# Attention in an encoder kernel: dividing by the softmax sum after the weighted sum instead of before it

**Profiler page.** The page is one execution under the profiler, slowest core; times in us unless marked ns, Lnnn a source line. Parts: engine busy times, 40 slices in busy tenths (PEclk is TensorE's granted clock), DMA queues, the critical chain, the costliest instruction groups (busy, mean ns, idle before and its releaser), DMA issues.

```text
span 918.9 us, 12112 instructions
## 1 busy us (share of the span) xinstructions
PE 913.3 (99%) x4358; PEld 752.9 (82%) x4358; DVE 524.8 (57%) x631; ACT 441.5 (48%) x524; POOL 54.0 (6%) x112
## 2 busy tenths in 40 slices
PE   9999999999999999999999999999999999999998
PEld 7888888887788888888888888888877888888886
DVE  6645554577967445455476445454689574554542
ACT  7544443467846345345264443453787373543530
POOL 2300000111100000000010000000210100000000
PEclk9999999999999999999999999999999999999999
DMA  8999999843264664654456645645431675564531
GB/s 291 267 208 257 167 232 234 221 138 138 93 224 157 227 216 137 223 188 158 160 198 207 236 155 185 226 145 183 138 138 48 228 232 180 183 221 159 184 122 46
DMA packets 119581, 168.86 MB, mean 184 GB/s; under 512 B 5948, under 2 KB 98424, under 8 KB 119544
## 3 DMA queue, kind: packets, MB, share of 16 engines
q1 hardware_dynamic: 117536, 163.47, 52.4%
q0 software_dynamic: 1504, 4.73, 7.5%
q10 hardware_dynamic: 504, 0.16, 0.1%
HBM read 165.19 MB, written 3.14 MB: 183 GB/s over the span
## 4 chain that ended last, share of the span: by engine, by line
PE 95%; DVE 4%; DMA 0%; issue 0%; ACT 0%; SPq 0%; DVEq 0%
PE U L994 19%; PE U L997 18%; PE U L995 18%; PE C L994 6%; PE C L997 6%; PE C L995 6%; PE D L994 5%; PE D L997 5%; PE D L995 5%; PE TR L1049 2%; PE TR L1132 1%; DVE sc L853 1%; PE TR L1032 1%; DVE w_lo L686 1%; PE D L1164 1%; DVE sc L890 0%
## 5 line engine op out<-in xcount | busy, mean ns | idle before, releaser
L686 DVE TENSOR_TENSOR w_lo<-raw,w_hi 128x2048 fp32r<-128x2048 f32 x150 | 340.4, 2289 | 114.3 <-ACT w_hi L461 113.9
L994 PE MATMUL U<-w_hi,xT_hi 128*128 128x512 f32 (+1 forms) x784 | 307.8, 393 | 0.3 <-DVE xT_lo L747 0.3
L461 ACT ACTIVATE w_hi<-raw 128x2048 fp32r<-128x2048 f32 x150 | 283.7, 1918 | 47.4 <-DMA raw<-in_ffn_w_in_dram 30.1
L997 PE MATMUL U<-w_hi,xT_lo 128*128 128x512 f32 (+1 forms) x784 | 302.5, 386 | 0.0
L995 PE MATMUL U<-w_lo,xT_hi 128*128 128x512 f32 (+1 forms) x784 | 301.8, 385 | 0.0
L997 PEld LDWEIGHTS U<-w_hi,xT_lo 128*128 128x128 f32 x784 | 147.2, 188 | 30.4
L994 PEld LDWEIGHTS U<-w_hi,xT_hi 128*128 128x128 f32 x784 | 147.4, 188 | 28.7 <-DVE xT_lo L747 0.5
L995 PEld LDWEIGHTS U<-w_lo,xT_hi 128*128 128x128 f32 x784 | 147.5, 188 | 27.9
L487 ACT ACTIVATE hT_hi<-TR 128x256 fp32r<-128x256 f32 x88 | 29.4, 382 | 244.8 <-PE TR L1049 244.8
L708 DVE TENSOR_TENSOR hT_lo<-TR,hT_hi 128x256 fp32r<-128x256 f32 x88 | 33.5, 419 | 169.1 <-ACT hT_hi L487 169.1
L483 ACT ACTIVATE small<-U,inv 128x256 f32<-128x256 f32 x88 | 41.8, 475 | 115.0 <-PE D L997 78.1
(11 more groups left out here) (121 smaller groups left out, 709.4 us busy)
## 6 DMA issues: line engine op xcount, KB each, us to landing
raw<-in_ffn_w_in_dram SPq DMA_DIRECT2D x168, 512.0 KB, 4.8
raw<-in_ffn_w_out_dram SPq DMA_DIRECT2D x88, 512.0 KB, 5.3
raw<-in_w_mix_in_dram SPq DMA_DIRECT2D x28, 512.0 KB, 4.7
raw<-in_w_mix_out_dram SPq DMA_DIRECT2D x16, 512.0 KB, 3.8
raw<-in_ffn_w_in_dram SPq DMA_DIRECT2D x16, 256.0 KB, 4.5
bias_rows<-brow POOLq DMA_DIRECT2D x8, 255.5 KB, 11.3
bias<-bias_rows POOLq DMA_DIRECT2D x8, 192.0 KB, 6.0
xs<-in_x_dram SPq DMA_DIRECT2D x2, 512.0 KB, 5.0
```

Source lines behind the costliest of these rows:

```text
L461: act.activation(w_hi[:, p % SLOTS, :], raw[:, p % RAW, :], ACT.Copy).then_inc(hi_ready, 1)
L686: dve.tensor_tensor(w_lo[:, p % SLOTS, :], raw[:, p % RAW, :], w_hi[:, p % SLOTS, :].bitcast(F32), ALU.subtract).then_inc(lo_ready, 1)
L994: pe.matmul(out_, x_hi, w_hi[:, slot, c], start=start, stop=False)
L997: last = pe.matmul(out_, x_lo, w_hi[:, slot, c], start=False, stop=stop)
```

**Starting point.**

| what | value |
|---|---|
| median of three runs | 921.09 us |
| the profiled execution's own time | 920.75 us |
| its span in the trace | 918.9 us |
| busy: TensorE matmul, weight load | 913.3 us (99%), 752.9 us (82%) |
| busy: VectorE, ScalarE, GpSimd | 524.8 us (57%), 441.5 us (48%), 54.0 us (6%) |
| chain that ended last | TensorE 95%, VectorE 4% |
| granted TensorE clock | 9 tenths or more in every one of 40 slices |

**Computes.**

```python
m = jnp.maximum(jnp.max(s, axis=-1, keepdims=True), sink_l)
p = jnp.exp(s - m)
p = p / (jnp.sum(p, axis=-1, keepdims=True) + jnp.exp(sink_l - m))
o = jnp.einsum('bnhgqk,bnkhd->bnqhgd', p.astype(vw.dtype), vw)
...
x = x + jnp.concatenate([out_a, out_b], axis=-1) @ w_mix_out[l]
```

**Modification.** The probabilities are transposed undivided. `weighted` takes the transposed probabilities as the stationary operand and the values as the moving one, so that PV holds heads side by side for each position. VectorE multiplies PV by the reciprocal sum of each head in one instruction for a whole tile (`attended`) and writes it to a new buffer `o`; TensorE transposes `o` in a new fill for each tile (`o0`, `o1`), and the two engines split that. `normalise`, `take_o` and `take_o_lo` are gone. The weight splits and some other calls in the programs of ScalarE and VectorE stand in another order, and the bias rows share the memory of `o`.

```diff
-FILLS = ["ws", "k0", "k1", "q0", "q1", "p0a", "p0b", "p1a", "p1b", "p2a", "p2b", "p3a", "p3b", "a0", "a1"]
+FILLS = ["ws", "k0", "k1", "q0", "q1", "p0a", "p0b", "p1a", "p1b", "p2a", "p2b", "o0", "p3a", "p3b", "a0", "o1", "a1"]
...
# ScalarE
                 squares_v(L, 1)
+                split(L, POS_OUT)
                 exps(L, 2)
                 evacuate(L, "p1a", pT[:, 0, :])
-                split(L, POS_OUT)
+                split(L, POS_OUT + 1)
                 exps(L, 3)
                 evacuate(L, "p2a", pT[:, 0, :])
-                take_o(L, 0)
                 take(L, "U0", qs[:, 0, :], ACT.Gelu_apprx_tanh, MIX_A)
-                split(L, POS_OUT + 1)
+                evacuate(L, "o0", xT_hi[:, 4:8, 0:P])
                 evacuate(L, "p3a", pT[:, 0, :])
+                split(L, POS_OUT + 2)
                 take(L, "U1", qs[:, 1, :], ACT.Gelu_apprx_tanh, MIX_A)
-                split(L, POS_OUT + 2)
-                take_o(L, 1)
                 evacuate(L, "a0", xT_hi[:, 0:4, 0:P])
+                evacuate(L, "o1", xT_hi[:, 4:8, P:2 * P])
...
# VectorE
-            def normalise(L, r):
-
-                t, half = divmod(r, 2)
-                c = t * NH + 4 * half
-                cs = slice(c, c + 4)
-                dve.wait_ge(probs_ready, L * 4 + (r + 1))
+            def attended(L, t):
+
+                cs = slice(t * NH, (t + 1) * NH)
+                dve.wait_ge(probs_ready, L * 4 + (2 * t + 2))
                 step(dve.tensor_tensor(dtot[:, cs], den[:, cs], esink[:, cs], ALU.add))
                 step(dve.reciprocal(rden[:, cs], dtot[:, cs]))
-                for i in range(4):
-                    last = dve.tensor_scalar(sc[:, r % 2, i, :], sc[:, r % 2, i, :], rden[:, c + i:c + i + 1], None,
-                                             ALU.mult)
-                last.then_inc(probs_normed, 1)
...
+                dve.wait_ge(pv_ready, L * 4 + (2 * t + 2))
+                dve.tensor_tensor(o[:, :].rearrange("p (h d) -> p h d", h=NH),
+                                  PV[:, :].rearrange("p (h d) -> p h d", h=NH),
+                                  rden[:, cs].unsqueeze(2).to_broadcast([P, NH, HD]), ALU.mult).then_inc(o_done, 1)
...
-                normalise(L, 0)
+                split(L, POS_U + 1)
                 biased(L, 1)
-                split(L, POS_U + 1)
+                sum_of(L, "V0", 20, NG, P)
                 evacuate(L, "p0b", pT[:, 1, :])
-                sum_of(L, "V0", 20, NG, P)
+                scale_v(L, 0)
                 biased(L, 2)
-                normalise(L, 1)
-                scale_v(L, 0)
+                sum_of(L, "V1", 24, NG, P)
                 evacuate(L, "p1b", pT[:, 1, :])
-                sum_of(L, "V1", 24, NG, P)
+                scale_v(L, 1)
+                split(L, POS_OUT)
                 biased(L, 3)
-                normalise(L, 2)
-                scale_v(L, 1)
-                normalise(L, 3)
+                attended(L, 0)
                 evacuate(L, "p2b", pT[:, 1, :])
-                take_o_lo(L, 0)
-                split(L, POS_OUT)
+                split(L, POS_OUT + 1)
                 gated(L, 0)
+                evacuate(L, "o0", xT_lo[:, 4:8, 0:P], xT_hi[:, 4:8, 0:P])
                 evacuate(L, "p3b", pT[:, 1, :])
-                split(L, POS_OUT + 1)
+                split(L, POS_OUT + 2)
+                evacuate(L, "a0", xT_lo[:, 0:4, 0:P], xT_hi[:, 0:4, 0:P])
+                attended(L, 1)
                 gated(L, 1)
-                take_o_lo(L, 1)
-                evacuate(L, "a0", xT_lo[:, 0:4, 0:P], xT_hi[:, 0:4, 0:P])
-                split(L, POS_OUT + 2)
+                evacuate(L, "o1", xT_lo[:, 4:8, P:2 * P], xT_hi[:, 4:8, P:2 * P])
...
# TensorE
             def probs_T(L, r):
-                pe.wait_ge(probs_normed, L * 4 + (r + 1))
+                pe.wait_ge(probs_ready, L * 4 + (r + 1))
...
-                for b in range(2):
-                    for i in range(2):
-                        c = (i * 2 + b) * P
-                        last = pe.matmul(PV[i * HD:(i + 1) * HD, half * S:(half + 1) * S],
-                                         kv[:, b, (2 + half) * HD:(3 + half) * HD], pT[:, :, c:c + P],
-                                         start=(b == 0), stop=(b == 1))
+                for i in range(4):
+                    hh = 4 * half + i
+                    for b in range(2):
+                        c = ((i % 2) * 2 + b) * P
+                        last = pe.matmul(PV[:, hh * HD:(hh + 1) * HD], pT[:, i // 2, c:c + P],
+                                         kv[:, b, (2 + half) * HD:(3 + half) * HD], start=(b == 0), stop=(b == 1))
...
                 project(L, POS_U, 1, 0, U[0][:, :], MIX_A)
+                pe.wait_ge(o_done, L * 2 + 1)
+                fill(L, "o0", [o[:, i * P:(i + 1) * P] for i in range(4)])
                 weighted(L, 2)
                 probs_T(L, 3)
...
                 mix_out_of(L, 0, 0)
+                pe.wait_ge(o_done, L * 2 + 2)
+                fill(L, "o1", [o[:, i * P:(i + 1) * P] for i in range(4)])
                 mix_out_of(L, 1, 0)
```

More of the change, by code:

```diff
@@ L77, in runs_of_buckets @@
     return [(int(rel[a]), int(rel[z - 1]) + 1, int(b[a])) for a, z in zip(cuts, cuts[1:])]
-FILLS = ["ws", "k0", "k1", "q0", "q1", "p0a", "p0b", "p1a", "p1b", "p2a", "p2b", "p3a", "p3b", "a0", "a1"]
+FILLS = ["ws", "k0", "k1", "q0", "q1", "p0a", "p0b", "p1a", "p1b", "p2a", "p2b", "o0", "p3a", "p3b", "a0", "o1", "a1"]
 BY_ACT = [n for n in FILLS if not n.endswith("b")]
-BY_DVE = [n for n in FILLS if n.endswith("b") or n[0] in "kqa"]
+BY_DVE = [n for n in FILLS if n.endswith("b") or n[0] in "kqoa"]
 PROJ = ["KV", "Q", "V", "U"]
@@ L145, in encoder @@
         wsT = sb("wsT", [P, NG * P])
+        o = sb("o", [P, NH * HD])
         sq = sb("sq", [P, MIX_A])
@@ L169, in encoder @@
         rb = sb("rb", [NH, N_BUCKETS])
-        brow = sb("brow", [NH, RELS])[:, :]
+        brow = o[0:NH, 0:RELS]
         U = [bank("U0"), bank("U1")]
@@ L229, in encoder @@
         pv_ready = sem("pv_ready")
-        probs_normed = sem("probs_normed")
-        o_hi_done = sem("o_hi_done")
-        o_lo_done = sem("o_lo_done")
+        o_done = sem("o_done")
         sg_ready = sem("sg_ready")
@@ L588, in evacuate @@
                 act.activation(dst, src, ACT.Copy, scale=scale).then_inc(tr_act, 1)
[L590 to L594, removed]
             def exps(L, r):
@@ L1158, in weighted @@
                 pe.wait_ge(tr_dve, n_of(L, BY_DVE, f"p{r}b"))
-                if r == 2:
-                    pe.wait_ge(o_lo_done, L * 2 + 1)
-                for b in range(2):
-                    for i in range(2):
-                        c = (i * 2 + b) * P
-                        last = pe.matmul(PV[i * HD:(i + 1) * HD, half * S:(half + 1) * S],
-                                         kv[:, b, (2 + half) * HD:(3 + half) * HD], pT[:, :, c:c + P],
-                                         start=(b == 0), stop=(b == 1))
+                for i in range(4):
[4 more added lines that the diff above has]
+                                         kv[:, b, (2 + half) * HD:(3 + half) * HD], start=(b == 0), stop=(b == 1))
                 last.then_inc(pv_ready, 1)
@@ L1258, in _ @@
                 pe.wait_ge(scores_biased, L * 4 + 4)
-                pe.wait_ge(o_lo_done, L * 2 + 1)
+                pe.wait_ge(tr_dve, n_of(L, BY_DVE, "o0"))
                 mix_out_of(L, 0, 0)
+                pe.wait_ge(o_done, L * 2 + 2)
+                fill(L, "o1", [o[:, i * P:(i + 1) * P] for i in range(4)])
                 mix_out_of(L, 1, 0)
@@ L1266, in _ @@
                 mix_out_of(L, 3, 0).then_inc(acc_ready, 1)
-                pe.wait_ge(o_lo_done, L * 2 + 2)
+                pe.wait_ge(tr_dve, n_of(L, BY_DVE, "o1"))
                 mix_out_of(L, 0, 1)
```

**Outcome.** The kernel now needs 0.60% more time.

The changed kernel takes 926.76 us (median of four runs, 926.72 to 926.94) against 921.16 us for the kernel before in the same runs: 5.6 us slower, ratio 1.0060 with a 95% interval of 1.0042 to 1.0078. The profiled execution took 926.88 us, its span is 925.1 us.

What follows compares the result with a forecast made beforehand. The prediction took TensorE to bound the kernel. Fills 1.8, sums 2.8 and new waits 0.8, less 1.0 from a freed VectorE, gave +4.4 us, 925.5 us; range 921.0 to 930.0 us, chance of slower 0.75.

Steps and rivals of the forecast that it cites:

- TensorE sets the pace, so the work taken from VectorE gives back little: Whole attention stretch: TensorE busy nearly throughout, holding 95% of the chain; its wait for VectorE's normalising only 0.4 us, both layers.
- The two new fills cost 1.8 us: Output fills on TensorE: two fills of four transposes a layer, 0.44 us each, 0.9 us a layer, 1.8 us in all.
- The sum costs 0.085 us a pass, 2.8 us more in all: Weighted sum on TensorE: 16 passes at an estimated 0.085 us take 1.36 us against 1.01, 2.8 us more over eight.
- A new wait of 0.4 us a layer on the bank that the last probability transposes share with the first output fill: Last probability transposes: their second half waits for VectorE's subtraction in the shared buffer, 0.4 us a layer, 0.8 in all.
- the forecast 248.8: First layer: VectorE's subtraction on the shared buffer, following the gating that ended at 248.1 us, put at about 248.8 us.
- the forecast 248.4: First layer: TensorE would want the second half of the last probability transposes by 248.4 us, with the added work.
- At most 1 us is given back, by a freed VectorE: Normalising on VectorE: its removal returns TensorE's 0.21 us gap and start-up around it, at most about 0.5 us a layer.

**Why the prediction was right, and where its terms were off.**

The main cause of the measured 5.6 us (921.16 to 926.76 us) is TensorE's own work in the weighted sum. With the transposed probabilities as the stationary operand (the one that the weight loads bring in, while the other moves over it), each of the 16 passes loads 128 columns of weights to move only 64, and the load sets the pace: 1.73 us a sum, where the old form, two column halves at once, took 1.01. The new sum alone, put into the kernel before, cost 3.53 us (924.76 us); the sum, the transposes and the missing division together, with none of the new waits, gave 926.46 us. Below, the stretch is the time of one layer from TensorE's first projection of the mix to its output projection of the second row tile; it grew by 6.06 us in both layers together.

- **TensorE sets the pace, so the work taken from VectorE gives back little.** Right. With the division left out and nothing else changed the kernel took 920.49 us against 921.09 in the same runs. The interval of that ratio, 0.9984 to 1.0003, includes no change, but the stretch was 0.27 and 0.29 us shorter in the two layers. The chain of waits had put two groups of scalings, 2.3 us, into each layer. A chain names what released the last wait; what its removal was worth here is little more than the idle time of the engine that waited, a gap of 0.21 us ahead of TensorE's transposes.
- **The two new fills cost 1.8 us.** Right: doubling two fills a layer, on top of the new sum, lengthened the stretch by 0.86 and 0.85 us, 1.7 us in all.
- **The sum costs 0.085 us a pass, 2.8 us more in all.** This is the step that failed, a mis-sized term. The prediction had both bounds, the load (0.111 us a pass, read from the spatial products with the same load) and the 64 columns (0.056 us), and took a value between them. Here the two did not average: the slower one set the pace. It measured 1.73/16 = 0.108 us a pass, 0.72 us more a sum, 5.8 us over eight. With loads of 64 columns, and so half of the output, and the same 64 moving columns, the loads began 0.058 us apart where they had begun 0.112 us apart. The Trainium skill (TensorE: Matmul & The Clock Gate, section "LDWEIGHTS (loading the stationary operand)") gives a load time in ns of the column count over 1.2, by which an estimate is 107 ns for 128 columns and 53 for 64. The distances between loads in these traces, 112 and 58 ns, are about 5 ns above each.
- **A new wait of 0.4 us a layer on the bank that the last probability transposes share with the first output fill.** It didn't come in the changed kernel. The subtraction ended at 248.64 + 0.68 = 249.32 us, 0.5 us behind the forecast 248.8, but TensorE came to the second half of those transposes only at 249.30 + 0.44 = 249.74 us, 1.3 us behind the forecast 248.4. That forecast had left out the three longer sums ahead of it; with the prediction's own 0.35 us for each it would have been later than the subtraction, with no wait. With the sums put back to 1.01 us the wait came, 0.9 us in the two layers. The mechanism is there; the term that failed is when TensorE arrives.
- **At most 1 us is given back, by a freed VectorE.** Too much for the division, about 0.6 us, and another part was not seen. The new sum alone moves the stretch by 3.97 us in the two layers where its passes add 5.76: 1.8 us come back. About 0.6 us are the wait for the division; the other 1.2 us are stalls of about 0.15 us at each half-width sum, where TensorE goes from 128x64 products to 128x128 ones. They stayed (1.03 us for eight transposes) with the division left out, so that they are no wait for VectorE, and went (0.88 us) with the new sum; with its loads made 64 wide they came back (1.04 us). The Trainium skill (TensorEngine Tiling (Array Packing), section "Key Properties") says that a change of the tiling mode drains TensorE. The 0.15 us agree with a drain, but no run here separates a drain from another cost of the change.

The forecast sum, 1.8 + 2.8 + 0.8 - 1.0 = 4.4 us, so came near partly by luck: 3 us too little for the sum was made up in part by a wait that did not come and by stalls that went unseen. By the two traces and the runs it is: sums 5.76, stalls and division back 1.79, fills 1.71, and 0.38 left for new waits and the new order, 6.06 us in the stretch. Of the 0.38, 0.12 is shown: the second output fill of the first layer took 0.56 us where four transposes take 0.44, as its weight loads waited 0.33 us for VectorE's division of the sums. What makes the rest stays open. That putting the old sum back in the changed kernel gave only 2.46 us (924.30 us) doesn't speak against this: TensorE then ran into 1.5 us of new waits, on the shared bank and on ScalarE, and the stalls came back.

**What to carry to other kernels.**

Before an operand is made stationary, compare its columns with those that move over it: here a pass cost the larger of load and move, so that 128 columns loaded for 64 moved took nearly twice the time of 64 loaded (0.112 against 0.058 us), and the price could be read beforehand from a row with the same load (0.111 us). Where one engine is busy from end to end, an algebraic saving on another engine is worth little more than the idle time that the first spends on it (0.6 us here, where leaving the division out took 11.1 us of busy time off VectorE, 524.8 to 513.7), and the work that it adds there is paid for, less the waits and stalls that go with it (3.97 of 5.76 us for the sum). An experiment that undoes one part of a change can meet waits which that part was hiding, so add the part alone to the kernel before as well.

**What the runs showed of the hardware.**

- Float32 products of 64 and of 128 moving columns ran at the same pace behind a load of 128 columns: 1.73/16 = 0.108 us a pass for the sums, 0.89/8 = 0.111 us for the spatial products. With a load of 64 columns the 64 moved at 0.058 us.
- A sum of 128x64 products cost a stall of about 0.15 us. The chain puts it into the next 128x128 group (1.03 against 0.88 us for eight transposes, 0.59 against 0.44 for four). By the starting times a part lies ahead of the sum: from the last full-width product to the first of the sum it took 0.32 us with half-width loads (233.74 to 234.06 us) and 0.23 us with full ones (233.94 to 234.17 us in the changed kernel). The waits of the products don't show it; the weight loads are idle on both sides of such a sum, put down to issue (0.36 us ahead of it with half the width, 0.39 us behind it with the division left out).
